# Key pages of the sample tokens: scored by TensorE and fetched page by page from SyncE's queue

## The chip, the cores and the metric

One Trainium2 chip, one core. The metric is device time in microseconds of one execution, from first to last instruction with what lies around them, as the median of several runs. Engines are named as in the profile: PE is TensorE (matrix products; PEld its weight loads), DVE is VectorE, ACT is ScalarE, POOL is GpSimd, SP is SyncE, which here only issues DMAs. Each engine works through its own list of instructions in order and waits on semaphores for the others; `SPq`, `ACTq` and `POOLq` mark DMA issues of those engines.

## The reference, cut to what matters

One step of a one-layer decoder for a prompt of 256 tokens and for 8 sample tokens, each with 2048 past positions in a paged cache (16 pages of 128 positions, 8 heads of 64). For the sample tokens, with `hd` = 64:

```
kmean = jnp.mean(kblk.astype(jnp.float32), axis=2)                  # key blocks of 256
gate = jnp.einsum('qhd,nhd->hqn', qc, kmean[b])
_, sel = lax.top_k(gate, 3)                                         # 3 past blocks of 8, and the own block
logits = jnp.einsum('qhd,hqnkd->hqnk', qc, ksel) * scale - slopes * dist
probs = jax.nn.softmax(jnp.where(valid, logits, -jnp.inf))
out = jnp.einsum('hqnk,hqnkd->qhd', probs, vsel)
```

Around it: a projection of all 264 tokens to q, k, v, memory queries and the inputs of a short convolution; attention of the prompt to itself and of all tokens to 256 memory tokens; an output projection with layer norm; and a mixture of 32 experts, 4 for each token, with 12 MB of float32 weights for each expert; a second layer norm.

## The kernel before

Everything is float32 and written by hand, engine by engine, in one function `layer_kernel`; an engine's order is the order of its calls, and each wait is written out. The work comes in stages.

**Projection.** TensorE makes a list of `tiles` (L371): small parameters, x turned so that tokens are columns (`xt`, eight tiles, L565), the query projection (`proj` CQ), the sample queries as rows (`qs`), the C and h projections, memory turned (`mt`, L578), memory keys and values (`mkv`, four tiles), the other projections, and last nine tiles that turn keys, values and memory back to rows. ScalarE copies each tile out of PSUM. SyncE loads the weights (L436 to L446). A tile of `proj` is eight products of 128x128 by 128x264.

**Sample keys.** GpSimd fetches the 16 pages of one sample token (4 MB, a batch `b` of eight) with two indirect DMAs of 2 MB (`load_part` L1364, `load_keys` L1371) into one of two rings of 64 KB on each partition, `ring_a` and `ring_b`. `ring_a` first holds the C/h and memory weights (`w_in_b`, `w_mem`). TensorE spreads each query over all partitions (`spread` L534, listed in `SPREAD_AFTER` L378); GpSimd multiplies the last quarters of the pages by it (`multiply_back` L1393), VectorE the others (`multiply` L1540), and VectorE sums each head's 64 products (`reduce` L1548). One operation covers 128x2048 elements.

**Attention units.** Twelve units (4 memory heads, 8 prompt heads) run as a pipeline through TensorE, VectorE (`unit_visit` L1557), ScalarE and back (L659 to L672). VectorE's last key operations stand between the units. When keys are scored, TensorE turns the scores into rows (`turn_scores` L648) after unit 9; VectorE sums blocks, picks three, adds positions and the penalty; ScalarE takes the exponential of 64x2048 (L1169); TensorE turns them back (L694).

**Values.** GpSimd fetches value pages into the same rings (`load_values` L1383), TensorE multiplies them by the probabilities (L788 to L802), 16 products of 128x32 by 128x512 for each batch, with the prompt's output projection (`out_proj` L701), memory attention and norms between. SyncE loads w_out (L450) and the memory cache (L456, when the units' values are done), and after the last values have landed (L472 to L474) the first weights of expert 0:

```
sp.wait_ge(unit_read, 2 * (NS - 1))
for part in range(2):
    sp.wait_ge(ring_in[(NS - 1) % 2][part], ring_total(NS - 1))
```

**Routing and experts.** After the sample's output projection and norm come routing and a block table; then SyncE loads the weights of experts 1 to 31 in a loop, with a number read into a register for each (`value_load`, L502) and twelve DMAs of 1 MB whose address is worked out from the expert's register (L505, L509). Every engine runs the blocks of 32 token slots.

Of the kernel before, what the change touches and what calls it, by code (L numbers as in the profile page):

```python
# [47 lines left out]
def layer_kernel(nc, x_prompt, x_sample, cache_k, cache_v, cache_mem_k, cache_mem_v, state_conv, page_table,  # L48
# [10 lines left out]
    HEADS = cache_k.shape[3]  # L59
# [3 lines left out]
    NMEM = mem_prompt.shape[1]  # L63
    PAGES = page_table.shape[1]
    NPHYS = cache_k.shape[1]
# [30 lines left out]
    with ctx:  # L96
# [7 lines left out]
        CONSTS, SMALLS = 1330, 912  # L104
# [11 lines left out]
        seli = sb("seli", [ROWS, 8], U32)  # L116
        rowi = sb("rowi", [PARTS, 9], I32)
        q_wide_c = sb("q_wide_c", [PARTS, AW])
# [48 lines left out]
        logits = gate_up_w[0:ROWS, 3, 0:PAST]  # L167
        w_o = gate_up_w[:, 4:8, :].rearrange("p s (u n) -> p (s u) n", u=2)

        mem_rows = work[:, 0:2 * D].rearrange("p (c d) -> p c d", c=2)  # L170
        mem_x = work[:, 2 * D:2 * D + KC * NMEM].rearrange("p (k t) -> p k t", k=KC)
# [5 lines left out]
        q_wide = [gate_up_w[:, 1, 0:AW], gate_up_w[:, 3, 0:AW], q_wide_c[:, :], gate_up_w[:, 4, 0:AW]]  # L177
# [14 lines left out]
        def part_b(n, rows=PARTS):  # L192
# [52 lines left out]
        sum_logits = part_b(E)  # L245
# [4 lines left out]
        dsel = const(8, ROWS)  # L250
# [10 lines left out]
        po_new = scratch(ROWS, NS)  # L261
        po_spread = scratch(8, ROWS)
        own = scratch(1, ROWS)
        stat = scratch(16, ROWS)
        gate8 = scratch(8, ROWS)
        gate_part = scratch(4 * NBLK, ROWS).rearrange("p (n i) -> p n i", n=NBLK)
        top8 = scratch(8, ROWS)
        seli_f = scratch(8, ROWS)
        pen = scratch(8, ROWS)
# [41 lines left out]
        x_in, mem_in, pages_in, smalls_in = sem("x_in"), sem("mem_in"), sem("pages_in"), sem("smalls_in")  # L311
# [13 lines left out]
        qb_ready, front_scored, back_scored = sem("query_spread"), sem("front_keys_scored"), sem("back_keys_scored")  # L325
        back_multiplied, query_kept = sem("back_keys_multiplied"), sem("query_spread_kept")
# [8 lines left out]
        lg_ready, so_ready, own_ready = sem("router_logits"), sem("own_spread"), sem("own_score")  # L335
        l_ready, sm_max, sm_exp = sem("score_rows"), sem("softmax_max"), sem("softmax_exp")
        sm_p, ptt_ready, ptt_copied = sem("softmax_done"), sem("probs_turned"), sem("probs_turned_copied")
        po_ready, po_copied, pv_done = sem("own_prob_spread"), sem("own_prob_copied"), sem("page_values")
# [18 lines left out]
        gained, inv_ready, own_kept = sem("final_rows_gained"), sem("unit_inverse_sums"), sem("own_score_kept")  # L357
# [13 lines left out]
        tiles = ([("small", i) for i in range(3)] + [("xt", k) for k in range(KC)] + [("proj", CQ + j) for j in range(4)] +  # L371
                 [("qs", 0)] + [("proj", CC + j) for j in range(4)] + [("mt", k) for k in range(KC)] +
# [5 lines left out]
        SPREAD_AFTER = {("qs", 0): (0, 1), ("mkv", 0): (2,), ("mkv", 3): (3,), ("proj", CK + 2): (4,), ("proj", CV): (5,),  # L378
                        ("proj", CV + 2): (6,), ("proj", CB): (7,)}
# [6 lines left out]
        KEPT = NS - 1  # L386

        BLOCK_ORDER = ((0, 1), (0, 0), (1, 1), (1, 0))

        BACK_ORDER = [b for b in range(NS) if b != KEPT - 1] + [KEPT - 1]  # L390

        def back_count(b):

            return BACK_ORDER.index(b) + 1

# [4 lines left out]
        K_HALF = [1, 1] + [b % 2 for b in range(2, NS)]  # L400

        def ring_total(b):

            return 16 * (K_HALF.count(b % 2) + b // 2 + 1)

        LOGIT_BANK = [bank[3], bank[5], bank[6], bank[7]]

        MEM_BANK = [bank[0], bank[1], bank[0], bank[1]]

        def keys_total(b):  # L410

            return 16 * K_HALF[:b + 1].count(K_HALF[b])
# [1649 lines left out]
```

## Time and profile before

| | before |
|---|---|
| median of 3 runs | 1324.86 us (1324.31 to 1324.99) |
| profiled execution | 1325.73 us |
| span of its instructions | 1323.9 us |
| mean granted TensorE clock | 0.879 |
| TensorE busy | 1030.6 us (78%) |
| VectorE, ScalarE, GpSimd busy | 531.0, 228.9, 152.3 us |
| moved by the DMA engines | 499.13 MB, mean 377 GB/s |

The profile comes from one execution. A busy time is the sum of an engine's instructions, a share of the span says little about which stage is bound; that is read from rates and waits of a stretch, and from the chain of work that ended last, which is followed back from the last instruction to what released each step.

### The profile page before, as it was taken

The page shows a single profiled execution, that of the slowest core. Times are in us where ns is not written, and L with a number is a line of the kernel's source. Part 1 is how long each engine was busy: PE and PEld are TensorE (multiplying, and loading weights), DVE is VectorE, ACT ScalarE, POOL GpSimd, SP SyncE. Part 2 cuts the span into 40 slices and gives each one's busy share as a digit, 9 for nine tenths or more (in the row PEclk, how much of TensorE's full clock was granted, in tenths as well). Part 3 has the DMA queues.
Part 4 walks back from the last instruction along what each step waited for, and adds up shares of the span by engine and source line. Part 5 has one row for each costly group of instructions (what it writes and reads, how often), then busy time and mean ns, then how long its engine had stood idle before and what let it go on. Part 6 is the DMA issues. An engine that isn't in the chain of part 4 may idle for free.

```text
span 1323.9 us, 20019 instructions
## 1 busy us (share of the span) xinstructions
PE 1030.6 (78%) x7278; PEld 399.6 (30%) x7279; DVE 531.0 (40%) x953; ACT 228.9 (17%) x504; POOL 152.3 (12%) x136
## 2 busy tenths in 40 slices
PE   7998678977985999855556659975778975868956
PEld 5776343433231333211012113221212321222313
DVE  1699884358432444421112123422414441223414
ACT  1212451222111112100010111110111110101112
POOL 2576722205200000000000000000000000000000
PEclk9999678987998999987677779987989997979978
DMA  9986998988999938899999999799999799999993
GB/s 364 398 315 254 358 366 299 391 367 327 370 422 422 422 123 340 346 423 422 423 421 423 421 423 422 318 422 421 423 421 422 318 420 423 421 423 421 423 422 123
DMA packets 72404, 499.13 MB, mean 377 GB/s; under 512 B 7357, under 2 KB 7930, under 8 KB 19034
## 3 DMA queue, kind: packets, MB, share of 16 engines
q1 hardware_dynamic: 66336, 429.88, 79.0%
q0 software_dynamic: 4688, 67.26, 12.6%
q10 hardware_dynamic: 1354, 1.65, 0.3%
q8 instruction: 16, 0.26, 0.1%
q14 instruction: 10, 0.08, 0.0%
HBM read 496.06 MB, written 2.71 MB: 377 GB/s over the span
## 4 chain that ended last, share of the span: by engine, by line
DMA 43%; PE 39%; DVE 6%; issue 4%; POOL 3%; SPq 3%; ACT 1%; ACTq 0%; DVEq 0%; POOLq 0%
DMA gate_up_w<-in_w_gate_up 28%; PE bank L921 14%; DMA down_w<-in_w_down 11%; PE bank L970 10%; PE bank L577 2%; PE bank L705 2%; PE bank L982 2%; DVE down_w L1552 2%; PE bank L794 2%; SPq L505 1%; DMA ring_b<-in_cache_v,page_row 1%; DMA ring_b<-in_cache_k,page_row 1%; PE bank L893 1%; DMA ring_a<-in_cache_k,page_row 1%; POOL ring_b L1487 1%
## 5 line engine op out<-in xcount | busy, mean ns | idle before, releaser
L921 PE MATMUL bank<-gate_up_w,ring_b 128*32 128x512 f32 x3264 | 449.1, 657 | 207.8 <-DMA gate_up_w<-in_w_gate_up 207.7
L1897 DVE TENSOR_TENSOR ring_b<-bank,work 32x512 f32<-32x512 f32 x100 | 68.4, 684 | 486.4 <-ACT work L1268 484.8
L921 PEld LDWEIGHTS bank<-gate_up_w,ring_b 128*32 128x32 f32 x3264 | 89.3, 114 | 454.2 <-DMA gate_up_w<-in_w_gate_up 303.9
L970 PE MATMUL bank<-down_w,ring_b 128*32 128x512 f32 x1632 | 190.2, 598 | 16.9 <-DMA down_w<-in_w_down 16.9
L1494 POOL TENSOR_TENSOR gate_up_w<-gate_up_w,ring_a 128x1024 f32<-128x1024 f32 x1 | 2.3, 2344 | 973.8 <-ACT gate_up_w L1314 973.8
L1268 ACT ACTIVATE work<-bank 32x512 f32<-32x512 f32 x100 | 58.8, 588 | 242.1 <-PE bank L970 240.8
L970 PEld LDWEIGHTS bank<-down_w,ring_b 128*32 128x32 f32 x1632 | 51.2, 111 | 152.1 <-issue 115.8
L1922 DVE TENSOR_SCALAR ring_b<-bank 128x256 f32<-128x256 f32 x51 | 21.7, 425 | 158.3 <-PE bank L921 158.3
L1262 ACT ACTIVATE ring_b<-bank 128x256 f32<-128x256 f32 x51 | 19.5, 383 | 348.0 <-PE bank L947 348.0
L577 PE MATMUL bank<-x_cols,gate_up_w 128*128 128x264 f32 x256 | 61.9, 404 | 0.6 <-ACT x_cols L1106 0.6
L577 PEld LDWEIGHTS bank<-x_cols,gate_up_w 128*128 128x128 f32 x256 | 50.5, 199 | 13.3 <-ACT down_w L1106 2.3
L1273 ACT ACTIVATE ring_b<-ring_b 128x256 f32<-128x256 f32 x51 | 21.2, 416 | 191.4 <-DVE ring_b L1922 191.4
L1552 DVE TENSOR_REDUCE down_w<-ring_b 128x32 f32<-128x2048 f32 x20 | 45.3, 2280 | 2.4 <-POOL ring_b L1398 2.1
L982 PE MATMUL bank<-ring_b 128*128 128x264 f32 x192 | 45.9, 393 | 0.0
L1905 DVE TENSOR_TENSOR ring_a<-ring_a,bank 128x264 f32<-128x264 f32 x96 | 41.2, 430 | 4.9 <-PE bank L982 3.6
L1546 DVE TENSOR_TENSOR ring_b<-ring_b,bank 128x2048 f32<-128x2048 f32 x12 | 27.3, 2279 | 36.2 <-ACT gate_up_w L1112 25.2
L982 PEld LDWEIGHTS bank<-ring_b 128*128 128x128 f32 x192 | 35.3, 188 | 15.8 <-issue 10.1
L1398 POOL TENSOR_TENSOR ring_b<-ring_b,gate_up_w 128x2048 f32<-128x2048 f32 x8 | 36.2, 4538 | 33.3 <-ACT gate_up_w L1112 24.4
L705 PE MATMUL bank<-gate_up_w,x_cols 128*128 128x512 f32 x64 | 31.1, 643 | 3.5 <-DVE x_cols L1742 3.5
L893 PE MATMUL bank<-x_cols,ring_b 128*64 128x512 bf16 x200 | 31.5, 395 | 2.2 <-POOLq L1490 2.2
L947 PEld LDWEIGHTS bank<-consts,ring_b 128*128 128x128 f32 x102 | 16.2, 207 | 50.4 <-issue 31.9
L947 PE MATMUL bank<-consts,ring_b 128*128 128x128 f32 x102 | 27.4, 355 | 0.0
(370 smaller groups left out, 1029.0 us busy)
## 6 DMA issues: line engine op xcount, KB each, us to landing
gate_up_w<-in_w_gate_up SPq DMA_DIRECT2D x256, 1024.0 KB, 15.1
down_w<-in_w_down SPq DMA_DIRECT2D x128, 1024.0 KB, 11.9
gate_up_w<-in_w_in SPq DMA_DIRECT2D x4, 2048.0 KB, 18.6
gate_up_w<-in_w_out SPq DMA_DIRECT2D x1, 4096.0 KB, 20.7
ring_a<-in_w_in SPq DMA_DIRECT2D x1, 2048.0 KB, 25.8
ring_a<-in_w_mem_kv SPq DMA_DIRECT2D x1, 2048.0 KB, 27.8
down_w<-in_cache_mem_v SPq DMA_DIRECT2D x1, 2048.0 KB, 15.9
x_rows<-in_x_prompt SPq DMA_DIRECT2D x1, 1024.0 KB
```

The source lines that it names most:

```text
L577: last = pe.matmul(out[:, 0:T], w, x_cols[:, k, :], start=(k == 0), stop=(k == KC - 1))
L705: last = pe.matmul(banks[half][0:rows, :], o_cols[:, j, c * PARTS:c * PARTS + rows], w_o[:, j, half * HALF:(half + 1) * HALF], start=(j == ...
L893: pe.matmul(p_gather[half * PAIR:(half + 1) * PAIR, :], slot_hot_b[:, c, :], x_pieces[c][piece][:, half * HALF:(half + 1) * HALF], start=( ...
L921: last = pe.matmul(p_gu[side][g * SLOTS:(g + 1) * SLOTS, :], xg_t[:, k % 4, k // 4, side * SLOTS:(side + 1) * SLOTS], gate_up_w[:, k, :].r ...
L947: last = pe.transpose(p_hid_t[:, r * PARTS:(r + 1) * PARTS], hid.rearrange("p (c r) -> p r c", r=2)[:, r, :], ident[:, :])
L970: last = pe.matmul(p_down[at_row:at_row + SLOTS, :], hid_t[:, r, k, :], down_rows[:, k, r, h * HALF:(h + 1) * HALF], start=(k == 0), stop= ...
L982: pe.matmul(bank[5 + u % 3][:, 0:T], quad_rows[:, u * PARTS:(u + 1) * PARTS], slot_weight_t, start=True, stop=True).then_inc(sum_ready, 1)
L1268: act.activation(down_part[h * PAIR:h * PAIR + SLOTS, :], bank[1][h * PAIR + SLOTS:(h + 1) * PAIR, :], ACT.Copy)\
L1398: pool.tensor_tensor(pages, pages, q_wide[b % 4].unsqueeze(1).broadcast_to([PARTS, 4, AW]), ALU.mult)\
L1552: last = dve.tensor_reduce(scores[:, 4 * q:4 * q + 4, b * HEADS:(b + 1) * HEADS], page_quarter(b, q).rearrange("p (g h d) -> p g h d", g=4 ...
L1897: dve.tensor_tensor(quad_rows[block * SLOTS:(block + 1) * SLOTS, h * HALF:(h + 1) * HALF], bank[1][h * PAIR:h * PAIR + SLOTS, :], down_par ...
L1905: dve.tensor_tensor(expert_sum[:, u, :], expert_sum[:, u, :], bank[5 + u % 3][:, 0:T], ALU.add)\
```

## The change

Outside the kernel the inputs are laid out differently: `x_turned` and `mem_prompt` come turned, and each page of `cache_k` comes as 128 rows of 2 KB, head elements on partitions, so that a page is one DMA of 128 x 2 KB. The tiles `xt` and `mt`, the query spreads, and VectorE's and GpSimd's key operations go. VectorE places the queries on a diagonal once (`place_queries`), and TensorE scores a batch with 16 products of 128x32 by 128x512 (`score_keys`), after tiles named in `SCORED_AFTER`, the last batch among the units. SyncE fetches all 128 pages, one DMA each, its page number read into a register from `page_all`; GpSimd fetches none (`POOL_PAGES` is empty). Scores lie on 128 partitions in four parts, so gate sums, choice, penalty, exponential and turning are done in another form and at other places among the units, and the parts' maxima and sums are joined later (`turn_parts`, `part_weights`, `scale_rows`). SyncE's wait for the last values ahead of expert 0's weights goes, and the second norm's parameters are loaded behind those first weights; the prompt rows are loaded late. Cut to its core:

```diff
-        SPREAD_AFTER = {("qs", 0): (0, 1), ("mkv", 0): (2,), ("mkv", 3): (3,), ("proj", CK + 2): (4,), ("proj", CV): (5,),
-                        ("proj", CV + 2): (6,), ("proj", CB): (7,)}
+        SCORED_AFTER = {("mkv", 3): 0, ("proj", CK + 1): 1, ("proj", CK + 3): 2, ("proj", CV + 1): 3, ("proj", CV + 3): 4,
+                        ("proj", CM + 1): 5, ("proj", CB + 1): 6}
+        def ring_of(b):
+            return (b + 1) % 2
+        SP_PAGES, POOL_PAGES = range(PAGES), range(0)
+        LAST_KEYS_AT = 2
# SyncE
+            def load_keys(b, pages):
+                if b:
+                    if b == 1:
+                        sp.wait_ge(tile_ready, tile_no[("mkv", 3)] + 1)
+                    else:
+                        sp.wait_ge(keys_scored, b - 1)
+                for g in pages:
+                    at_page = sp.value_load(page_all[0:1, b * PAGES + g:b * PAGES + g + 1], min_val=0, max_val=NPHYS - 1)
+                    sp.dma_start(ring[ring_of(b)][:, g * AW:(g + 1) * AW],
+                                 cache_k[bass.ds(at_page, 1)].rearrange("a p n -> (a p) n")).then_inc(keys_in[ring_of(b)], 16)
+            sp.dma_start(page_all, page_table.rearrange("b g -> (b g)")[None, :].broadcast_to([PARTS, NS * PAGES]))\
+            sp.dma_start(x_cols.rearrange("p k t -> p (k t)"), x_turned).then_inc(x_in, 16)
...
-            sp.wait_ge(ring_in[1][1], 16)
+            sp.wait_ge(pages_in, 32)
+            load_keys(0, SP_PAGES)
             sp.dma_start(w_in_a[:, :, 512:1024], w_in_k[:, :, 512:1024]).then_inc(w_k_in, 16)
+            load_keys(1, SP_PAGES)
             sp.dma_start(w_in_a[:, :, 1024:1536], w_in_k[:, :, 1024:1536]).then_inc(w_v_in, 16)
+            load_keys(2, SP_PAGES)
             sp.dma_start(w_in_a[:, :, 1536:2048], w_in_k[:, :, 1536:2048]).then_inc(w_m_in, 16)
+            for b in range(3, NS):
+                load_keys(b, SP_PAGES)
             sp.wait_ge(tile_ready, tile_no[("proj", CB + 1)] + 1)
...
-            sp.wait_ge(unit_read, 2 * (NS - 1))
-            for part in range(2):
-                sp.wait_ge(ring_in[(NS - 1) % 2][part], ring_total(NS - 1))
-            sp.dma_start(ln2_gain, ln2_g[0][None, :].broadcast_to([PARTS, D])).then_inc(ln2_in, 16)
-            sp.dma_start(ln2_bias, ln2_b[0][None, :].broadcast_to([PARTS, D])).then_inc(ln2_in, 16)
             sp.wait_ge(pieces_ready, 3)
# TensorE
+            def score_keys(b):
+                if b == 0:
+                    pe.wait_ge(query_placed, 1)
+                pe.wait_ge(keys_in[ring_of(b)], keys_total(b))
+                pages = ring[ring_of(b)].rearrange("p (g c t n) -> p c t g n", g=PAGES, c=4, t=4)
+                for c in range(4):
+                    for t in range(4):
+                        last = pe.matmul(KEY_BANK[b // 4][32 * t:32 * t + 32, :], q_diag[c][:, b, :], pages[:, c, t],
+                                         start=(b % 4 == 0 and c == 0), stop=(b % 4 == 3 and c == 3))
+                last.then_inc(keys_scored, 1)
...
-                if i == 9:
-                    turn_scores()
+                if i == LAST_KEYS_AT:
+                    spread_own()
+                    score_keys(NS - 1)
+                if i == LAST_KEYS_AT + 2:
+                    sum_gates()
+                if i == LAST_KEYS_AT + 3:
+                    spread_penalty()
+                if i == LAST_KEYS_AT + 5:
+                    turn_exps()
# ScalarE, among the units
+                if i == LAST_KEYS_AT + 5:
+                    sample_exps()
+                if i == LAST_KEYS_AT + 6:
+                    keep_turned_exps()
# VectorE
-            score_front(0)
-            score_back(0)
...
+            place_queries()
+            shift_places()
+            own_scores()
+            gate_sums(0)
+            add_places(0)
+            for i in range(NU + 1):
+                unit_visit(i)
...
# GpSimd
+            for part in range(2):
+                load_values(0, part)
+            for part in range(2):
+                load_values(1, part)
```

`load_values` of the first two batches now waits for `keys_scored` 7 and 8.

## Rows read from the trace of the kernel before

**Rows 1.** The page's slices: GB/s in 40 equal parts of the span.

```profile
GB/s 364 398 315 254 358 366 299 391 367 327 370 422 422 422 123 340 346 423 422 423 421 423 421 423 422 318 422 421 423 421 422 318 420 423 421 423 421 423 422 123
```

**Rows 2.** Stretches: length, busy us of PE, PEld, DVE, ACT, POOL; clock, DMA share, GB/s.

```profile
25.00:50.00 25.00, 23.75 (x96) 18.52 (x96) 13.44 (x6) 4.12 (x9) 12.83 (x9) 0.93 1.04 388
60.00:128.00 68.00, 64.79 (x284) 51.03 (x283) 65.56 (x30) 12.26 (x29) 47.45 (x18) 0.97 0.73 289
128.00:160.00 32.00, 18.10 (x61) 10.25 (x61) 25.86 (x27) 12.19 (x38) 24.98 (x12) 0.63 0.91 351
225.00:280.00 55.00, 52.16 (x353) 20.79 (x352) 20.35 (x30) 9.77 (x14) 8.68 (x8) 0.97 0.82 333
```

**Rows 3.** The chain that ended last, in order of time: start us, us, what.

```profile
138.10 16.27 DMA ring_b<-in_cache_k,page_row
...
215.49 9.81 PE bank L705 x16
...
257.70 16.87 DMA ring_b<-in_cache_v,page_row
...
311.25 0.18 DVE work L1944
```

**Rows 4.** TensorE's timeline, 8 to 160 us: start us, us, line, operation [idle before].

```profile
16.22 16.11 PE L577 MATMUL bank<-x_cols,gate_up_w 128*128 128x264 f32 x64 [0.57 <-ACT x_cols L1106]
...
34.17 1.98 PE L541 MATMUL bank<-down_w,consts 8*128 8x512 f32 x4 [0.68 <-ACT down_w L1106]
...
52.11 2.19 PE L581 MATMUL bank<-consts,work 128*128 128x128 f32 x16
55.06 3.69 PE L587 MATMUL bank<-work,ring_a 128*128 128x256 f32 x16 [0.76 <-ACT work L1106]
...
59.73 10.63 PE L587 MATMUL bank<-work,ring_a 128*128 128x256 f32 x48
...
123.79 0.38 PE L593 MATMUL bank<-consts,down_w 128*8 128x128 f32 x2
...
128.62 1.14 PE L615 MATMUL bank<-down_w 64*128 64x256 f32 x8 [0.95 <-ACT work L1106]
```

**Rows 5.** The load of w_q (L439, issued at 1.8 us) by its line.

```profile
DMA to landing us min/median/max: 10.9/10.9/10.9
```

**Rows 6.** SyncE's instructions by line: duration ns min/median/max, first and last start us.

```profile
L502 SPq TENSOR_LOAD <-last_block x31: 263/268/475, 312.5 to 1255.9; - x31
...
L504 SPq FUSED_REGOPS  x1: 42/42/42, 1256.5 to 1256.5; - x1
...
L505 SPq DMA_DIRECT2D gate_up_w<-in_w_gate_up x6: 332/332/336, 1256.7 to 1259.6; - x6
```

**Rows 7.** TensorE's timeline, 195 to 216 us: the value products of batch 1.

```profile
206.90 3.64 PE L794 MATMUL bank<-ring_b,down_w 128*32 128x512 f32 x32
```

**Rows 8.** The page's DMA issues: count, KB each, median us to landing.

```profile
work<-in_cache_mem_k SPq DMA_DIRECT2D x2, 512.0 KB, 3.9
```

**Rows 9.** ScalarE's timeline, 127 to 142 us.

```profile
127.71 0.79 ACTq L1115 DMA_DIRECT2D out<-in_state_conv  x1
...
133.56 0.59 ACTq L1123 DMA_DIRECT2D out<-gate_up_w  x1
141.81 0.47 ACT L1138 ACTIVATE work<-bank,small 128x256 f32<-128x256 f32 x1 [13.24 <-DVE small L1568]
```

**Rows 10.** TensorE's timeline, 157 to 276 us: probabilities turned (L631), the last value product.

```profile
157.88 0.65 PE L631 MATMUL bank<-consts,work 128*128 128x128 f32 x4
...
169.04 0.55 PE L631 MATMUL bank<-consts,work 128*128 128x128 f32 x3
...
274.62 2.79 PE L794 MATMUL bank<-ring_b,down_w 128*32 128x512 f32 x16 [2.74 <-DMA ring_b<-in_cache_v,page_row]
```

**Rows 11.** SyncE's timeline, 0 to 340 us: the memory keys.

```profile
184.41 1.01 SPq L456 DMA_DIRECT2D work<-in_cache_mem_k  x2
```

**Rows 12.** ScalarE's timeline, 238 to 262 us: the third bias piece.

```profile
256.45 1.91 ACT L1190 ACTIVATE work<-gate_up_w 32x2048 bf16<-32x2048 f32 x1 [7.23 <-DVE gate_up_w L1766]
```

More of the change, by code:

```diff
@@ L368, in layer_kernel @@
         dve_n, pool_n = Counter(sem("dve_step")), Counter(sem("pool_step"))
-        tiles = ([("small", i) for i in range(3)] + [("xt", k) for k in range(KC)] + [("proj", CQ + j) for j in range(4)] +
-                 [("qs", 0)] + [("proj", CC + j) for j in range(4)] + [("mt", k) for k in range(KC)] +
+        tiles = ([("small", i) for i in range(3)] + [("proj", CQ + j) for j in range(4)] +
+                 [("proj", CC + j) for j in range(4)] + [("qs", 0)] +
                  [("mkv", j) for j in range(4)] + [("proj", CK + j) for j in range(8)] +
@@ new lines, in sum_gates, with spread_penalty @@
+            def sum_gates():
+                pe.wait_ge(gates_ready, 2)
+                pe.matmul(SMALL_BANK[0:SLOTS, GATE_AT:GATE_AT + 2 * NBLK], sum_logits, gate_part.rearrange("p u n -> p (u n)"),
+                          start=True, stop=True).then_inc(small_made, 1)
+            def spread_penalty():
+                pe.wait_ge(small_ready, PENALTY)
+                for t in range(4):
+                    last = pe.matmul(SMALL_BANK[32 * t:32 * t + 32, PEN_AT:PEN_AT + 2 * NBLK], ident[0:SLOTS, 0:SLOTS],
+                                     pen.rearrange("p u n -> p (u n)"), start=True, stop=True)
+                last.then_inc(small_made, 1)
@@ new lines, in turn_exps, with turn_parts @@
+            def turn_exps():
+                for u in range(2):
+                    pe.wait_ge(sm_exp, u + 1)
+                    for j in range(4):
+                        last = pe.transpose(TURNED_BANK[u][:, j * PARTS:(j + 1) * PARTS],
+                                            logits[:, u, j * PARTS:(j + 1) * PARTS], ident[:, :])
+                    last.then_inc(ptt_ready, 1)
+            def turn_parts():
+                pe.wait_ge(small_ready, OWN_EXPS)
+                pe.wait_ge(ptt_copied, 2)
+                for u in range(2):
+                    last = pe.matmul(bank[5][0:NS, u * PARTS:(u + 1) * PARTS], po_spread[:, u, :], ident[:, :],
+                                     start=True, stop=True)
+                last.then_inc(small_made, 1)
+                for i, part in enumerate((part_max, part_sum)):
+                    last = pe.matmul(SMALL_BANK[0:2, (2 + i) * PARTS:(3 + i) * PARTS], part, ident[:, :], start=True, stop=True)
+                last.then_inc(small_made, 1)
@@ L1369, in load_part @@
                                         bounds_check=2 * NPHYS * (PARTS // PAGES) - 1).then_inc(ring_in[half][part], 16)
-            def load_keys(b, part):
-                before = max((i for i in range(b) if K_HALF[i] == K_HALF[b]), default=None)
-                if b == 2:
-                    pool.wait_ge(tile_ready, tile_no[(("proj", CH + 1), ("mkv", 3))[part]] + 1)
-                elif before is not None and part == 0:
-                    pool.wait_ge(front_scored, before + 1)
-                elif before is not None:
-                    pool.wait_ge(back_scored, back_count(before))
-                load_part(rows_k, b, K_HALF[b], part)
+            rows_k = cache_k.rearrange("n p f -> (n p) f")
@@ new lines, in load_keys @@
+            def load_keys(b):
+                if b == 1:
+                    pool.wait_ge(tile_ready, tile_no[("mkv", 3)] + 1)
+                elif b:
+                    pool.wait_ge(keys_scored, b - 1)
+                for g in POOL_PAGES:
+                    pool.indirect_dma_start(ring[ring_of(b)][:, g * AW:(g + 1) * AW], None, rows_k,
+                                            bass.IndirectOffsetOnAxis(ap=page_at[:, b * PAGES + g:b * PAGES + g + 1], axis=0),
+                                            bounds_check=NPHYS * PARTS - 1).then_inc(ring_in[ring_of(b)][0], 16)
```

484 lines of the change are left out of this document (220 added, 264 removed).

## The prediction

> **What bounds the kernel now.** I read the page's slices first [rows 1], then stretches [rows 2], then the chain of work that ended last [rows 3]. The expert weights are 32 x 12 MB = 403 MB, and over most of the second half the DMA engines move 421 to 423 GB/s, the best rate of the whole trace [rows 1]. That half is bound by its weights and the change leaves it alone, so what counts is when it may start. The chain says what comes ahead of it: key pages land, VectorE multiplies and reduces them, the last part of the keys lands at 154.4 us (138.10 + 16.27), the sample's softmax follows, the output projection runs at 215.5, the last part of the values lands at 274.6, and 37 us of routing end at 311.4 [rows 3]. From 60 to 128 us VectorE is busy 65.6 of 68 us while the DMA engines move only 289 GB/s [rows 2]: there the key stage waits for VectorE. From 225 to 280 TensorE (52.2 of 55 us) and the value loads share the limit. The change takes VectorE's and GpSimd's key work away. Whether that is worth anything depends on what carries the keys instead.
>
> **Part 1, where the key stream can begin.** Of the first batch nothing is late: its 16 pages follow 8.5 MB of other loads, and its products are wanted only after 60 us. Batch 1 goes to ring_a, which holds the C/h and memory weights, so SyncE waits for the last mkv tile. That tile ends at 70.4 us now [rows 4]. Removed ahead of it: the turning of x, so that the projections start when w_q lands, at 12.7 (1.8 + 10.9) instead of 16.2 [rows 4, 5], 3.5 us; two query spreads with the wait ahead of them, 2.7; the turning of memory with the copy that follows, 3.0 (52.11 to 55.06); a third spread, 1.1, half of the four instructions at 34.17 [rows 4]. 70.4 - 10.3 = 60.1 us.
>
> **Part 2, the price of a page.** All 112 pages of batches 1 to 7 stand behind that wait on one queue, each a register load and a DMA whose address comes from it. SyncE does exactly this once per expert, and for the last expert without a wait between [rows 6]: the load begins at 1255.9, the next instruction at 1256.5 (0.58 us), address and move take 0.14, the DMA 0.34, and 0.05 pass to the next instruction. Sum 1.10 us a page. Six such DMAs in a row without the load start 0.58 us apart (1256.7 to 1259.6) [rows 6]. A page is 256 KB: at 1.10 us that is 238 GB/s, where rows of the same 2 KB moved at 388 GB/s from 25 to 50 us (0.68 us a page) [rows 2]. A batch of 16 pages takes 17.6 us. Beside it TensorE needs two projection tiles (3.5 to 4.0 us each) [rows 4] and 16 score products of 128x32 by 128x512, the shape of a batch of value products, 3.64 us [rows 7]: 11 to 12 us, so I put the scores at nothing, covered by SyncE. If that cover were gone they would be the bound (third rival). The bounds of the price: 0.58 us if the load cost nothing, 1.31 if every load took as the longest of the 31 did (475 ns against a median of 268) [rows 6]. I take 1.10, as that row is this very sequence, and allow 0.95 to 1.25.
>
> The Trainium skill ("DMA: Bandwidth & Descriptors", section "Issuing engines are not separate DMA queues") says that starting DMAs from several engines saves only the sequencer's time to start them, "which is usually small relative to the DMA itself"; by that rule 128 starts on one queue would hide behind their data. The trace's 1.10 us of start against 0.68 us of data disagrees for pieces of 256 KB; what the rule would make of the time is the first rival's 1340 us.
>
> Batch 6 is then issued at 60.1 + 96 x 1.10 + 1.0 for two weight loads = 166.7 us. It lands some 3 us later (an estimate from 512 KB of memory keys, 3.9 us from issue to landing [rows 8]) and is scored at 173.3. The waits for a free ring half cost nothing: batch b waits for batch b - 2, which was scored a batch earlier.
>
> **Part 3, from there to the end of the attention units.** TensorE's nine last tiles stand behind batch 6 on its queue, as long as 123.8 to 128.6 now [rows 4], so they end at 178.2 instead of 128.6. Then ScalarE issues its seven stores (127.7 to 134.2) [rows 9] ahead of the first exponential. Today they cost nothing, since ScalarE waits for VectorE until 141.8 in any case [rows 9]; now they are on the path: first exponential at 184.8. Two units later TensorE reaches the scores of batch 7, at 190; that batch (16 x 1.10 us behind batch 6, landing at 187.3) is just in time. Scores 3.6, then ten units at 2.8 us (four of them from 157.88 to 169.04) [rows 10], 1.5 more for the memory units, 2.5 for the last values, and 4 for what is now put among the units on ScalarE and VectorE (two exponentials and two copies of 128x512, the small operations of gate and penalty). VectorE's reductions leave the units, which I count at nothing, since units with one of them beside them ran at these 2.8 us. The units end at 229.6; now they end at 184.4, when SyncE asks for the memory keys [rows 11]. **+45 us.**
>
> **Part 4, from the units to the projection.** Now 31.1 us (184.4 to 215.5) [rows 3, 11], with the softmax tail between. After the change exponentials and their turning are done inside the units; what is left is the turning of conv rows, memory queries, the value product of batch 0, square sums, root, reciprocal and mix, some 27 us. **-4.** The first two batches of values and w_out, which start behind the last keys, have landed by then.
>
> **Part 5, expert 0's weights among the last values.** SyncE's waits ahead of them, for the last values, go. What is late next is the third bias piece, now done at 258.4 [rows 12]. Then 3 MB of expert weights run beside the last parts of the values, in a stretch that is nearly full (DMA 0.82 over 225 to 280, the pauses at its start and end taken in) [rows 2]. 3.15 MB at 422 GB/s is 7.4 us, and the second half of the last value product waits for nothing but its landing [rows 10]. Bounds 0 and 7.4; I take 6. That expert 0 lands earlier gains nothing, as routing ends later. **+6.** Routing and the expert loop stay as they are.
>
> **Sum.** 45 - 4 + 6 = +47 us on a profiled execution of 1325.7 (span 1323.9), which is 0.9 above the median of the runs, 1324.9: 1372 against 1325.7, or **1371 us** against the median, rounded down.
>
> **Rivals.** *Issuing is hidden:* SyncE loads the next number while data move, and the pages flow at 388 GB/s. For it: a DMA takes 0.34 us to start and several to land [rows 6, 8]. Against it: [rows 6] shows load, address and DMA one after another on SyncE. Then batches 1 to 6 and the two weight loads, 29.4 MB, take 76 us instead of 106.6: 1371 - 31 = 1340.
>
> *The other side:* the same stream at the trace's best rate, so that data alone bound it at SyncE's queue from 60 us until batch 6 has landed. At 422 GB/s the stretch is 70 us, 37 less; the values then also come into a queue with room, and part 5's 6 us go: 1328, or 1323 with the units at the lower end of part 3. This is the mechanism that could end not slower, and it decides once a page costs no more than its data at that rate, 0.62 us; each 0.1 us more is 9.6 us. For it: 422 GB/s is seen for long stretches [rows 1]; against it: not one stretch with 2 KB rows reached it, and no load overlaps a DMA.
>
> *TensorE becomes the bound:* between batches it idles about 6 us. From 128 to 160 us, with TensorE busy 18.1 of 32, it was granted 0.63 of its clock [rows 2]. At the lower level, 1.2 GHz, two tiles and the scores take 22 to 23 us, 5 more than SyncE's 17.6, for six batches: +30, 1401. Against it: TensorE would then hardly idle, and its busy stretches were granted 0.93 to 0.97 [rows 2].
>
> **How the numbers follow.** Forecast 0.88, issuing hidden 0.04, the other side 0.03, TensorE 0.05. A measurement of this kernel tells about 0.2% (2.6 us) from no change. The forecast's own range: a page at 0.95 to 1.25 is -14 to +14, part 5 is -6 to +1, parts 3 and 4 another 5 either way, and they do not all fall together: 1350 to 1393. What lies outside is little more than the rivals, so this is the range. Slower 0.96 (forecast, hidden, TensorE, less 0.01), same 0.02, faster 0.02.
>
> **What would show it.** Right: SyncE's page DMAs 1.1 us apart from about 60 us on with no wait between them; DMA engines at some 240 GB/s through most of 80 to 165 us; VectorE nearly idle there; the units beginning near 180 and the first output projection near 256; expert weights landing among the last values. Wrong: pages under 0.7 us apart, or a register load that overlaps the DMA before it; scores that end long after their pages land, at a granted clock near half; units that end before 200.

## The result, and the profile after

The changed kernel takes 1386.34 us (median of 4 runs, 1380.73 to 1391.15) where the kernel before, beside it, takes 1324.59: a ratio of 1.0467, 95% interval 1.0422 to 1.0513. The forecast was 1371 with a range of 1350 to 1393: the direction and the range held, the time came out 15 us above the forecast. The profiled execution is the fastest of the four, 1380.73 (span 1378.9): 55.0 us over the 1325.73 of before, where the sum said 47.

First the page's slices, GB/s in 40 equal parts of the span, to stand beside [rows 1]:

```profile
GB/s 336 141 314 272 238 354 227 333 391 352 254 394 423 422 422 136 343 351 422 422 422 422 422 422 422 345 401 422 422 422 422 422 320 422 422 422 422 422 422 148
```

The half with the expert weights runs at the same 422 GB/s as before; the loss lies ahead of it. Then stretches of that first part (length, busy us of PE, PEld, DVE, ACT, POOL; clock, DMA share, GB/s), against [rows 2]:

```profile
60.00:128.00 68.00, 47.90 (x247) 26.93 (x247) 0.00 (x0) 3.12 (x8) 0.00 (x0) 0.82 0.87 286
128.00:160.00 32.00, 22.47 (x118) 12.11 (x117) 0.00 (x0) 1.17 (x3) 0.00 (x0) 0.89 0.78 236
184.00:206.00 22.00, 10.82 (x62) 4.68 (x63) 3.14 (x8) 4.46 (x14) 0.00 (x0) 0.61 1.02 396
```

From 60 to 128 us VectorE, which was the limit, does nothing at all, and from 128 to 160 the keys come at 236 GB/s, as forecast. What was not forecast is the third line: 22 us in which the DMA engines are full, TensorE is idle half of the time and the other compute engines are idle most of it.

The chain of work that ended last says what that stretch is (start us, us, what), against [rows 3]:

```profile
167.60 2.97 DMA ring_b<-in_cache_k
170.61 6.50 PE bank L576 x32
...
184.64 19.64 DMA out<-gate_up_w
204.38 0.45 ACT work L1221
...
256.86 29.02 DMA gate_up_w<-in_b_gate_up
285.90 1.91 ACT work L1259
...
307.98 22.59 DMA ring_a<-in_cache_v,page_row
330.62 3.30 PE bank L854 x16
```

The last key page of batch 6 is issued and lands within 1 us of the forecast; its scores (L576) take 6.5 us, where the forecast had 3.6. Then comes a store to the outputs, 19.6 us from its issue to the next instruction, which is ScalarE's first copy of turned probabilities (L1221). ScalarE's timeline shows the same wait in brackets, as idle time and what ended it:

```profile
184.64 2.16 ACTq L1176 DMA_DIRECT2D out<-gate_up_w  x1
186.85 0.47 ACT L1211 ACTIVATE work<-bank,small 128x256 f32<-128x256 f32 x1 [5.02 <-issue]
...
204.38 0.60 ACT L1221 ACTIVATE work<-bank 128x512 f32<-128x512 f32 x1 [14.46 <-DMA out<-gate_up_w]
```

The copy writes `probs_t`, which lies over the key rows that the stores read, so it waits until all six row stores have landed (1.6 MB). Only the first of the six reads the rows that the copy overwrites, so the wait is wider than it has to be. In the kernel before the same wait stands at the same place and costs nothing: there the last store was issued at 133.6 and VectorE let the first exponential start only at 141.8 [rows 9].

TensorE's timeline has the other late landing, batch 7's keys (scores at L576), and what follows. The 16 score products of a batch are 32 instructions in the trace, so x16 is half a batch:

```profile
200.53 3.49 PE L576 MATMUL bank<-ring_a,q_diag_low 128*32 128x512 f32 x16 [7.18 <-DMA ring_a<-in_cache_k]
203.85 1.89 PE L576 MATMUL bank<-ring_a,gate_up_w 128*32 128x512 f32 x16
...
264.99 8.91 PE L766 MATMUL bank<-gate_up_w,x_cols 128*128 128x512 f32 x16 [5.20 <-DVE x_cols L1772]
...
330.62 3.30 PE L854 MATMUL bank<-ring_a,down_w 128*32 128x512 f32 x16 [5.36 <-DMA ring_a<-in_cache_v,page_row]
```

GpSimd's first 4 MB of values are issued at 178.1 and 179.7, the first ahead of the last seven key pages, both ahead of the stores, and SyncE's 4 MB of w_out come right behind, at 185.8: all of it shares the DMA engines. SyncE's list gives the end of the units, when it asks for the memory keys, against [rows 11]:

```profile
185.80 0.45 SPq L484 DMA_DIRECT2D gate_up_w<-in_w_out  x1
...
241.97 0.91 SPq L492 DMA_DIRECT2D work<-in_cache_mem_k  x2
```

### The profile page after: what moved, and what is told of

Same layout as the page of the kernel before. It is cut to its first block, busy times and chain, and to the rows that moved or that the text cites. A ratio compares the mean times of both kernels' runs of the same rounds, so it can differ in the third digit from the quotient of the medians.

```text
span 1378.9 us, 21071 instructions
## 1 busy us (share of the span) xinstructions
PE 1047.6 (76%) x7486; PEld 397.4 (29%) x7487; DVE 424.0 (31%) x920; ACT 219.2 (16%) x484; POOL 72.0 (5%) x108
## 3 DMA queue, kind: packets, MB, share of 16 engines
q10 hardware_dynamic: 1354, 1.65, 0.3%
## 4 chain that ended last, share of the span: by engine, by line
DMA 44%; PE 37%; SPq 9%; issue 4%; DVE 2%; POOL 2%; ACT 1%; ACTq 0%; DVEq 0%; POOLq 0%
DMA gate_up_w<-in_w_gate_up 27%; PE bank L984 13%; DMA down_w<-in_w_down 11%; PE bank L1033 10%; SPq L462 3%; SPq L463 3%; PE bank L608 2%; DMA gate_up_w<-in_b_gate_up 2%; DMA ring_a<-in_cache_v,page_row 2%; PE bank L1045 2%; SPq L538 2%; DMA out<-gate_up_w 1%; PE bank L956 1%; PE bank L612 1%; POOL ring_b L1522 1%
## 5 line engine op out<-in xcount | busy, mean ns | idle before, releaser
L1331 ACT ACTIVATE ring_b<-bank 128x256 f32<-128x256 f32 x51 | 19.6, 384 | 347.0 <-PE bank L1010 347.0
L1165 ACT ACTIVATE down_w<-bank 128x264 f32<-128x264 f32 (+3 forms) x26 | 10.3, 397 | 156.9 <-PE bank L608 133.0
L576 PE MATMUL bank<-ring_a,q_diag_low 128*32 128x512 f32 x64 | 14.2, 1042 | 26.3 <-DMA ring_a<-in_cache_k 26.3
## 6 DMA issues: line engine op xcount, KB each, us to landing
gate_up_w<-in_w_gate_up SPq DMA_DIRECT2D x256, 1024.0 KB, 14.5
```

## The experiments

Every run was timed beside the kernel before on the same chip; the ratio is to that kernel, with its 95% interval.

| run | median us | ratio | interval |
|---|---|---|---|
| the changed kernel again | 1384.47 | 1.0431 | 1.0397 to 1.0465 |
| eight page numbers a load | 1374.89 | 1.0372 | 1.0323 to 1.0420 |
| first values and w_out held | 1377.98 | 1.0387 | 1.0345 to 1.0429 |
| wait for last values restored | 1375.68 | 1.0373 | 1.0326 to 1.0420 |
| eight numbers and held | 1349.38 | 1.0153 | 1.0113 to 1.0192 |
| pages shared with GpSimd | 1378.11 | 1.0381 | 1.0325 to 1.0436 |
| held, bias first | 1381.20 | 1.0422 | 1.0399 to 1.0445 |
| units earlier | 1326.57 | 0.9998 | 0.9978 to 1.0017 |
| units earlier, mended | 1323.71 | 0.9987 | 0.9964 to 1.0010 |
| and the mix first | 1321.14 | 0.9964 | 0.9937 to 0.9990 |

### The changed kernel again

> The changed kernel itself once more, so that the edits below are compared on one chip. All theories: 1380 to 1391 us as in its first four runs, 1.042 to 1.051 of the kernel before. Where its own runs differ by up to 10 us, the granted clock of the 1012 us of experts should go with the time (0.88 in the profiled run, the fastest); a difference already there before 366 us would speak against the clock.

1384.47 us, 1381.33 to 1388.22: the runs of this kernel spread over 7 to 10 us. Edits of it that differ by 5 us are therefore told apart by their traces, not by their medians. Its profiled execution was the longest of these, span 1386.5, 7.6 us over the first profile. By the timeline the first output projection starts at 271.75 in place of 264.99: 6.8 of the 7.6 us are there by then, before any expert. The first 3.3 of them stand already when SyncE asks for the memory keys (245.23 in place of 241.97). From there to the projection it takes 26.5 us in place of 23.0. The stretch that holds this, 30 us from the memory keys on:

```profile
246.00:276.00 30.00, 26.46 (x129) 12.20 (x128) 21.93 (x30) 3.56 (x8) 5.58 (x7) 0.73 0.98 312
```

against this in the first profile:

```profile
242.00:272.00 30.00, 24.39 (x136) 11.84 (x137) 23.44 (x31) 3.90 (x8) 5.58 (x7) 0.89 0.97 345
```

TensorE was granted 0.73 of its clock here and 0.89 there, with nearly the same work in both. So the expectation that the difference lies in the experts fell. That the clock is the cause of the spread is argued, from this pair and from the seven profiles set side by side under "Both at once"; no run shows it by an edit.

### Eight page numbers with one load: is it SyncE's price?

```diff
-                for g in pages:
-                    at_page = sp.value_load(page_all[0:1, ...], min_val=0, max_val=NPHYS - 1)
...
+                for g0 in range(pages.start, pages.stop, 8):
+                    at = b * PAGES + g0
+                    _, page_nos_of = nc.values_load_multi_w_load_instructions(page_all[0:1, at:at + 8], ...)
+                    for g, at_page in zip(range(g0, g0 + 8), page_nos_of):
...
```

The new form also leaves out the range arithmetic behind each load.

> SyncE loads eight page numbers into eight registers with one instruction and issues eight pages from them, 16 loads in place of 128; same pages, same addresses. Theory (SyncE's price of a page, 1.10 us, bounds the key stage): without load and range arithmetic a page costs some 0.5 us, data or TensorE bind at about 0.70 us, batch 7 lands near 153 us in place of 200, the units end some 30 us earlier and the time is about 1386 - 32 = 1354 us. Rival (the stream is bound by what is behind the queue, data of 2 KB rows or TensorE's scores at a low clock, at about the pace seen): pages still land about 1.1 us apart and the time stays within 5 us of the changed kernel, 1381 to 1391.

The price fell as the theory says. SyncE's instructions by line (duration ns min/median/max, first and last start):

```profile
L463 SPq TENSOR_LOAD <-x_rows x16: 521/526/742, 12.0 to 140.1; - x16
...
L467 SPq DMA_DIRECT2D ring_a<-in_cache_k x64: 332/333/4858, 60.8 to 145.1; - x64
```

The same two lines of the changed kernel, one number a load:

```profile
L462 SPq TENSOR_LOAD <-x_rows x128: 262/268/467, 11.9 to 184.7; - x128
...
L463 SPq DMA_DIRECT2D ring_a<-in_cache_k x64: 332/333/575, 60.9 to 185.4; - x64
```

The last page leaves at 145.1 in place of 185.4, 40 us earlier, and the first exponential stands at 155.89 in place of 186.85, 31 us earlier. Yet the time fell by 10 us and not by 32. ScalarE's timeline says where the rest went:

```profile
153.47 2.38 ACTq L1181 DMA_DIRECT2D out<-gate_up_w  x1
155.89 0.47 ACT L1216 ACTIVATE work<-bank,small 128x256 f32<-128x256 f32 x1 [4.94 <-issue]
...
188.00 0.60 ACT L1226 ACTIVATE work<-bank 128x512 f32<-128x512 f32 x1 [29.04 <-DMA out<-gate_up_w]
```

The wait for the stores grew from 14.5 to 29.0 us. All loads behind the keys came earlier as well, while the stores still lay behind them: w_out now at 145.5, the first values at 147.2 and 148.8, the stores from 151.0. So the expectation's theory held for the pages and not for the time (1354), and its rival held for neither: the page price was the bound of the key stage, and removing it exposed the next wait, one that the forecast had not named.

### First values and w_out held: do they delay the stores?

```diff
+            pool.wait_ge(rows_stored, 16 * 6)
             for part in range(2):
                 load_values(0, part)
...
+            sp.wait_ge(rows_stored, 16 * 6)
             sp.dma_start(w_o, ...)
```

> GpSimd's first two value loads (4 MB) and SyncE's load of w_out (4 MB) wait until ScalarE's six stores have landed; nothing else changes. Theory (the stores and the last eight key pages land late because these loads fill the DMA engines ahead of them): the stores land near 190 us in place of 204, the first copy of turned probabilities starts 12 us earlier, batch 7 is scored near 194, the units end near 230 and the time falls by 10 to 12 us. Rival (the stores' own writing takes these 18 us, whatever runs beside them): the copy still starts near 202 and the time stays, or rises by up to 5 us since the values start later.

```profile
186.91 1.09 ACTq L1177 DMA_DIRECT2D out<-gate_up_w  x1
...
192.27 0.60 ACT L1222 ACTIVATE work<-bank 128x512 f32<-128x512 f32 x1 [1.16 <-PE bank L656]
```

In ScalarE's timeline the copy now waits for TensorE and starts at 192.27, 12 us earlier: with neither values nor w_out beside them the stores land within 6 us of the last issue, so their own writing is not what takes 20. Batch 7 is scored at 200.9 in place of 205.8, by SyncE's next instruction, and not near 194. TensorE's timeline shows that it no longer waits for the keys:

```profile
194.49 3.64 PE L577 MATMUL bank<-ring_a,q_diag_low 128*32 128x512 f32 x16
197.90 2.89 PE L577 MATMUL bank<-ring_a,gate_up_w 128*32 128x512 f32 x16
```

It reaches the scores at 194.5 in place of 200.5 and takes 6.3 us for them, with 0.58 of its clock granted from 194 to 201, near the lower of its two levels (1.2 against 2.4 GHz); it had fallen to 0.52 from 186 to 194, behind 8 us at 1.00 in which TensorE was busy 4.1 us. So holding the loads took away 5 of the 12 us by which batch 7 was late. The units end at 234.5, 7.5 us earlier and not 12. Of the time only 6.5 us is seen between the medians, with overlapping intervals, and in the profile 1.5. TensorE's timeline shows one place where it was given back:

```profile
286.47 0.42 PE L820 MATMUL bank<-consts,work 32*128 32x32 f32 x2 [4.50 <-DVE work L1784]
```

That product waits, through VectorE and ScalarE, for the expert biases, which landed at 282.1, 32 us after their issue; in the changed kernel the wait at this place was 1.6 us.

### Held, and the biases ahead of the memory values

```diff
-            sp.dma_start(mem_v..., cache_mem_v[0]...)
...
             for r in range(3):
                 sp.dma_start(bias_left[...], b_gate_up[0])...
+            sp.dma_start(mem_v..., cache_mem_v[0]...)
```

> As the run with values and w_out held, and SyncE issues the three bias loads ahead of the memory values (2 MB) in place of behind them. Theory (the 7 us that holding gave at the units' end were lost again where ScalarE waits for the bias, which landed 32 us after its issue behind memory values and two batches of values, and kept TensorE idle for 4.5 us): the bias lands some 5 us earlier, by 277 us, TensorE's wait there goes, and the time is 1378 - 4 = 1374 us, 1369 to 1377. Rival (the value stage's own data set its end whatever the bias does): 1376 to 1380, with the last value part landing where it did, at 328 us.

1381.20 us, no gain between medians. The profiled execution is the fastest of the six, 1370.74. In it the biases land at 261.4, 21 us earlier and not 5, and TensorE's wait for them is gone, but a wait came up at the load that had been put behind:

```profile
297.34 3.67 PE L831 MATMUL bank<-down_w,small 128*32 128x256 f32 x32 [5.37 <-DMA down_w<-in_cache_mem_v]
```

Even so the second half of the last value product starts 8 us earlier than in the held run, which the rival ruled out. TensorE's timeline has it here, and in the held run:

```profile
320.62 1.92 PE L855 MATMUL bank<-ring_a,down_w 128*32 128x512 f32 x16 [0.91 <-DMA ring_a<-in_cache_v,page_row]
```

```profile
328.74 3.64 PE L855 MATMUL bank<-ring_a,down_w 128*32 128x512 f32 x16 [5.38 <-DMA ring_a<-in_cache_v,page_row]
```

Neither theory's number came out. The wait for the bias was real, and in this one execution moving the load gained 8 us; the median shows no gain, and why the other executions were longer stays open.

### Both at once

The two edits above (eight numbers a load; first values and w_out held) together:

> Both edits at once: eight page numbers loaded with one instruction, and the first values and w_out held until the six stores have landed. Theory (with cheap pages the stores' landing had become what bounds: in that run the first copy of turned probabilities stood 34 us behind the last store): the copy starts near 162 us in place of 188, the units end some 25 us earlier than with cheap pages alone, near 203, and the time is 1375 - 25 = 1350 us, 1343 to 1356. Rival (the value stage is bound by its own 37 MB, and values that start later give the gain back there, as most of it was when the values were held alone): 1367 us or more.

1349.38 us, as the theory said. The copy starts at 159.94 and the projection at 233.42, 31.6 us earlier than in the changed kernel. The two waits are thus one behind the other: removed one at a time they gave 10 and 6 us, together 35.

The units end at 210.4 and not near 203. Two stretches among them, in the form of [rows 2], show why:

```profile
168.00:182.00 14.00, 12.40 (x68) 6.85 (x66) 8.06 (x28) 9.98 (x31) 11.71 (x18) 1.00 1.01 423
183.00:204.00 21.00, 19.84 (x62) 11.58 (x63) 3.63 (x16) 13.62 (x45) 3.64 (x9) 0.51 0.53 215
```

From 183 to 204 TensorE is busy 19.8 of 21 us with 0.51 of its clock granted, which is the lower level; before, it was busy 12.4 of 14 us at 1.00, with a wait of 1.6 us just ahead of the change. Over seven profiles the length from the end of batch 7's scores (or from the first copy, where that is later) to the units' end, with nearly the same work each time, goes with the granted clock: 33.7 us at 1.00 (held) and at 0.98 (wait restored), 35.4 at 0.92 and 36.2 at 0.91 (the changed kernel twice), 38.4 at 0.86 (eight numbers), 42.6 at 0.68 (here) and 47.1 at 0.65 (pages shared).

### Pages shared between two queues

```diff
-        SP_PAGES, POOL_PAGES = range(PAGES), range(0)
+        SP_PAGES, POOL_PAGES = range(8), range(8, PAGES)
```

> Half of each batch's pages are issued from GpSimd's queue (indirect loads of the same 256 KB), half stay on SyncE as they are, each still with its register load. Theory (a page's price is time of SyncE's sequencer, not of the data): a batch's eight pages take SyncE 8.8 us in place of 17.6, batch 7 lands near 155 to 160 us, and the time comes out where the eight-number load came out, 1375 us, 1366 to 1383, since the stores' landing then bounds in the same way. Rival (the Trainium skill's rule that spreading the starts over engines saves little, as starting is small beside the transfer; as a mechanism: the pages stay where the data let them be): 1381 to 1391, as the changed kernel.

```profile
L463 SPq DMA_DIRECT2D ring_a<-in_cache_k x32: 332/338/5608, 60.2 to 148.6; - x32
...
L1450 POOL DMA_INDIRECT ring_a<-in_cache_k,x_rows x32: 1015/1019/1093, 60.2 to 150.3; - x32
```

With half of the pages on GpSimd's queue the last page leaves at 150.3 in place of 185.4, with every register load of SyncE's pages still there, and ScalarE then waits 29.2 us for its stores, as with cheap pages. 1378.11 us: where the eight-number load came out, within its interval. The rival's range begins 3 us above, so the time alone hardly tells the two apart; the pages' starts do. The Trainium skill's rule that starting on several engines saves little ("DMA: Bandwidth & Descriptors", section "Issuing engines are not separate DMA queues") does not hold for the starts of these 256 KB pieces, 35 us earlier here. The first sentence of that section, that DMAs of all issuing engines run on the same 16 DMA engines and interleave, is what the stores show: ScalarE's stores lay behind loads of SyncE and GpSimd.

### The wait for the last values restored

```diff
+            for part in range(2):
+                sp.wait_ge(ring_in[ring_of(NS - 1)][part], ring_total(NS - 1, part))
             sp.wait_ge(mpv_done, 1)
             load_down(*range(at_scores // (2 * D)))
             load_gate_up(3)
```

> SyncE's wait for the last two value parts stands again ahead of expert 0's first three weight loads, as in the kernel before. Theory of the prediction (these 3 MB run beside the last value parts and hold them up): the last part takes 16.9 us in place of 22.6 from issue to landing, the last value product starts 5 to 6 us earlier, and the time falls by 5 to 6 us. Rival (TensorE's own products set the end of the value stage, or the weights are given back later as they land after the routing): within 2 us of the changed kernel.

The chain shows the last value part:

```profile
307.68 16.74 DMA ring_a<-in_cache_v,page_row
```

16.74 us in place of 22.59, 5.9 us less, by the forecast's 6. The time: 1375.68 against 1384.47, with overlapping intervals; against the first profile 3.0 us less. The first expert block starts 7.5 us earlier (390.35 against 397.82), and over half of that is lost among the experts, for a cause that these runs leave open.

### A version with the units beside the key stream

The tiles do not need the keys; in the changed kernel TensorE's list makes them wait. This version scores later and puts the last two batches among the units (batch 6 behind the unit counted 3, batch 7 behind the one counted 6); it has the eight-number load and the restored wait, and the first copy waits for one store alone. These are four edits at once, and no run tells their shares apart:

```diff
-        SCORED_AFTER = {("mkv", 3): 0, ("proj", CK + 1): 1, ("proj", CK + 3): 2, ("proj", CV + 1): 3, ("proj", CV + 3): 4, ...}
+        SCORED_AFTER = {("mkv", 3): 0, ("proj", CK + 3): 1, ("proj", CV + 3): 2, ("proj", CM + 1): 3, ("proj", CB + 1): 4, ("mr", 1): 5}
+        SCORED_AT = {3: 6}
...
-        LAST_KEYS_AT = 2
+        LAST_KEYS_AT = 6
...
-                        act.wait_ge(rows_stored, 16 * 6)
+                        act.wait_ge(conv_stored, 16)
...
```

> A version meant to beat both: eight page numbers a load; TensorE makes all tiles ahead of the attention units without waiting for keys that land later (batch 1 scored after the K tiles, 2 after V, 3 and 4 among the rest, 5 after the last tile), batch 6 scored at the fourth unit, batch 7 at the seventh; the first copy of turned probabilities waits only for the store of the rows that it overwrites; SyncE waits for the last values ahead of expert 0's weights, as in the kernel before. Theory (units and page stream lie beside each other, TensorE saturated): last tile near 127 us, units end near 176, first output projection near 200, the last value product near 265, time 1305 to 1318 us, below both kernels. Rival (batch 7's products with gate and softmax behind them now come last, after the units): projection near 215, 1320 to 1332 us.

1326.57 us: no difference from the kernel before, outside the theory's 1305 to 1318 and inside the rival's 1320 to 1332. The projection starts at 217.6, near the rival's 215, but not for the rival's reason: batch 7 was scored by 172.4, well ahead of the units' end. The units ended at 194.6, not 176. ScalarE's timeline shows the first reason:

```profile
143.25 0.47 ACT L1222 ACTIVATE work<-bank,small 128x256 f32<-128x256 f32 x1 [14.37 <-DVE small L1608]
```

VectorE was late because it wanted a table of positions from GpSimd, which stood behind waits for scored batches that belong to an empty list of pages. The next run takes those waits out and scores batch 5 after the first two units' scores:

> The version with the units earlier, mended in two places that its trace showed: GpSimd no longer waits for scored batches ahead of the key positions (its loop over an empty list of pages kept those waits, so that VectorE's first unit stood at 142.5 us), and batch 5 is scored after the first two units' scores in place of ahead of them. Theory: first exponential near 135 us in place of 143, units end near 187 in place of 194, time 1326 - 7 = 1319 us, 1314 to 1323. Rival (batches 5 to 7 land no earlier, so that the units wait for them in other places): 1324 to 1328.

1323.71 us, units' end at 189.2, 5.4 us earlier: 3 us of time where 7 were expected, and by the ratios 1.5, with overlapping intervals. The units now wait for batch 6 (TensorE 4.7 us). The last run puts square sums and mix ahead of the value product and the memory scores:

> As the run before, and TensorE makes the prompt's square sums ahead of the value product of batch 0, VectorE mixes ahead of the memory scores, and the last two memory queries move behind the first half of the output projection. Theory (between the units' end and the projection lies a chain square sums, root, reciprocal, mix that starts 5 us late): the projection starts 5 to 6 us earlier after the units' end, 18 us in place of 24, and the time is 1313 us, 1308 to 1318. Rival (the memory rows, now later, or the last value parts bound instead): within 2 us of the run before.

1321.14 us, 0.9964 of the kernel before (0.9937 to 0.9990): the only version whose interval lies below the kernel before, by 0.4%. That is outside the theory's 1308 to 1318; the gain on the run before is 2.6 us, with overlapping intervals, just outside the rival's 2. In TensorE's timeline the projection starts 6 us earlier than in that run, 4.2 of them behind the units' end:

```profile
210.26 7.10 PE L777 MATMUL bank<-gate_up_w,x_cols 128*128 128x512 f32 x16 [1.54 <-DVE x_cols L1782]
...
252.41 1.92 PE L867 MATMUL bank<-ring_a,down_w 128*32 128x512 f32 x16 [2.17 <-DMA ring_a<-in_cache_v,page_row]
```

The second line is a new wait for values. By the last value product half of the 6 us is left (272.18 against 275.03 in the run before).

## Why the prediction was right, and where it was off

| step | forecast | profiled execution |
|---|---|---|
| key stream begins | 60.1 | 60.85 |
| one page | 1.10 us | 1.09 to 1.10 us |
| batch 6 issued, landed | 166.7, 169.7 | 167.6, 170.6 |
| first exponential | 184.8 | 186.85 |
| batch 7 scored | 193.6 | 205.8 |
| units end | 229.6 (+45) | 241.97 (+57.6) |
| units' end to projection | 27 (-4) | 23.0 (-8.1) |
| projection to last value product, against before | +6 | +6.5 |

**The range held by room meant for another term.** It allowed 14 us either way for the price of a page, which came out to 0.01 us, and 5 us for parts 3 and 4 together, where part 3 alone was 12 us off. That the direction was right, and by the queue that was named, was no luck; that 1386 lies within 1350 to 1393 was in part.

**Parts 1 and 2 held.** The stream begins within 0.8 us of the forecast, and a page costs what SyncE's one sequence per expert [rows 6] had shown. It was the bound: the eight-number load and the shared queues, two different ways to cheapen it, both moved the last page 35 to 40 us forward. The rule of the Trainium skill ("DMA: Bandwidth & Descriptors", section "Issuing engines are not separate DMA queues"), weighed there against the trace, was rightly set aside.

**Part 3 failed, mostly in one term.** The stores were counted with the 6.6 us that ScalarE takes to issue them; what waits for their landing was left out. The forecast said itself that the stores come onto the path, and costed the issue alone. It also had the first values start behind the last keys (part 4); GpSimd's loads of batch 0 wait only for batch 6's scores, so they left at 178.1, ahead of the stores and of the last seven pages. The landing cost 14.5 us of ScalarE's time, and batch 7's scores ended 12 us late; the two overlap, and the units ended 12.4 us behind the forecast. The held run shows the cause of the copy's wait (12 us earlier) and of 5 of batch 7's 12 us, and the run with both edits shows the size (25 us more than cheap pages alone).

A second, smaller term was the scores at 3.6 us a batch: batch 6's took 6.5, batch 7's 5.3, and 6.3 in the held run. TensorE's timeline has the first half of batch 6's, after an idle wait, beside the first half of batch 0's, which came behind other products without one:

```profile
60.05 1.92 PE L576 MATMUL bank<-ring_b,q_diag_low 128*32 128x512 f32 x16
...
170.61 3.64 PE L576 MATMUL bank<-ring_b,q_diag_low 128*32 128x512 f32 x16 [5.34 <-DMA ring_b<-in_cache_k]
```

The granted clock of these two stretches is the last number but two:

```profile
60.00:61.90 1.90, 1.90 (x21) 0.66 (x24) 0.00 (x0) 0.38 (x1) 0.00 (x0) 1.00 0.03 9
170.60:177.10 6.50, 6.49 (x33) 1.44 (x34) 0.00 (x0) 0.00 (x0) 0.00 (x0) 0.55 0.78 232
```

1.00 is the upper of TensorE's two levels, 2.4 GHz, and 0.55 is near the lower, 1.2 GHz. The third rival's fear came true in this place, for 3 us.

**Part 4 was too small** by 4 us, in the other direction, in this profile. In the second profile of the same kernel the stretch took 26.5 us, at a granted clock of 0.76 against 0.93 here, so the forecast's 27 is its size at a low clock. **Part 5** was right: 5.9 us of landing by experiment, though the profiles show only 3.0 of time.

With these the sum is 57.6 - 8.1 + 6.5 = 56.0 at the last value product, and 55.0 at the end. The median lies 6 us above the profiled execution, nearer to the second profile. There the same three are 60.8 - 4.6 + 5.4 = 61.6, and 62.6 at the end: part 4 as forecast, and part 3 off by 16. For the difference of the two profiles a cause is only argued.

**The rivals.** Hidden issue: no, pages stood 1.1 us apart. But its price, 1340, was mis-sized in the same way as the forecast: with pages at 0.5 us the time was 1374.9, and 1349.4 only once the stores were freed too. TensorE as the bound: not in the key stage of the changed kernel (22.5 of 32 us busy); with cheap pages it was busy 41.0 of the 41 us from 109 to 150, while the data came at 387 GB/s; and at the lower clock it was the bound in the units of the run with both edits (183 to 204 us). The other side, 1323 to 1328, was never near by cheaper pages alone; it took them together with a new order of the units, the restored wait and the narrower wait for the store.

## What to carry to other kernels

When a step is put onto the path, cost the landing of each DMA that something waits for, not only its issue, with the traffic that will be beside it then: stores that cost nothing in the kernel before cost 14 to 29 us of waiting once loads were issued ahead of them and VectorE no longer hid them. When two waits stand one behind the other, each removed alone looks worth little; test them together before either is dropped. A queue that reads addresses into registers should read many with one load. And where two executions differ, set the granted clock beside the length of the same stretch before blaming an edit.

## What the runs showed of the hardware that was not expected

One register load of eight numbers took SyncE 0.526 us, where a load of one took 0.268; with it, and without range arithmetic, SyncE's pages stood 0.52 us apart within a group of eight, in place of 1.10; no run tells the load's share from the arithmetic's. Pages then flowed at 387 GB/s from 84 to 150 us, so that rows of 2 KB did not reach the 422 GB/s of the expert weights here either. And 1.6 MB of stores, which landed within 6 us of their last issue with neither values nor w_out beside them, took 20 us in the changed kernel and 34 with cheap pages, where 8 MB of other engines' loads had been issued around them. TensorE ran half a batch of scores (16 instructions) in 1.92 us at a granted clock of 1.00 (60.0 to 61.9 us) and in 3.64 within a stretch at 0.55 (170.6 to 177.1). A wait just ahead does not decide it: in the held run the same half took 3.64 us without one, and with eight numbers a load another batch's took 1.92 right behind 3.0 us of waiting.
